# Encoder block on 8 cores: forget gates with channels on rows, bf16 in place of fp32 matmuls, recurrence interleaved anew, pool sums on GpSimd

### Which function is being tuned?

```python
q, k, v, g_out, f_low, p_in, xq, gates = split(h @ w_in)
f = f_low @ w_fu + b_f                        # rank 16 -> 512 channels
log_a = log_sigmoid(f) / 16
# recurrence over 64 chunks of 64 frames, 4 heads, state 128 x 256 per head
b = cumsum(log_a, within the chunk); b_end = b[last frame]
kt = k * exp(b_end - b); decay = exp(b_end)
state = decay * state + kt^T v                # every chunk
o = q state                                   # every frame reads the state at its chunk's end
o = rms_norm(o, per head) * silu(g_out)
pool = (trailing mean over 2/4/8/16 frames) - frame, then a 128x128 map for each of 4 groups
y_a = o @ w_up_gla; y_b = pool @ w_up_pool; y_c = attention(xq, mem) @ w_up_xattn
y = (sigmoid gates . (y_a, y_b, y_c)) @ w_o
```

### Which lines change?

- The forget values are computed with channels on rows (128 channels x 512 frames). Both factors are split into three bf16 parts that stand on 128 rows of one product, with term selectors in the constants (`c_part`); the bias is added by VectorE.
- The sums within chunks are made by a VectorE scan over a 65-column layout in which a zero column resets each chunk, and the decays are exponentials of its first columns. No fp32 product is left.
- Keys are projected with channels on rows, scaled there, and turned by 16 transposes in each half, in two groups of eight.
- The order of the slabs changes: keys before the second half of the values, and the pool and memory branches before the recurrent branch for all of D_MODEL.
- In chunks 0 to 3 two output-gate projections stand between update and read; in chunks 4 to 7 one branch output (12 products) does, and one follows it. The head norms are made in two halves of 256 frames; the norm's gain is applied when VectorE takes the outputs from PSUM.
- The window sums of the pool move from VectorE to GpSimd, between its weight loads, as two-operand additions and a separate scaling.

The core of the diff, in the order GpSimd, TensorE, ScalarE, VectorE:

```diff
+            def window_sums(u, g):
+                pool.wait_ge(act_done, A["p", u, g])
+                if u == 0 and g == 0:
+                    pool.wait_ge(const_in, 16 * 6)
+                n = 16 + U
+                src = pT_ext[:, g, :]
+                for s in range(g + 1):
+                    w = 1 << s
+                    dst = (plA, plB)[s % 2]
+                    if s:
+                        pool.wait_ge(pool_done, G["window", u, g, s - 1])
+                    elif g:
+                        pool.wait_ge(pool_done, G["mixed", u, g - 1])
+                    pool.tensor_tensor(out=dst[:, 2 * w - 1:n], in0=src[:, 2 * w - 1:n], in1=src[:, w - 1:n - w],
+                                       op=ALU.add).then_inc(pool_done, G.tick("window", u, g, s))
+                    src = dst
+                other = (plA, plB)[(g + 1) % 2]
+                pool.wait_ge(pool_done, G["window", u, g, g])
+                pool.tensor_scalar(out=other[:, 16:n], in0=src[:, 16:n], scalar1=0.5 ** (g + 1), scalar2=0.0,
+                                   op0=ALU.mult, op1=ALU.add).then_inc(pool_done, G.tick("mean", u, g))
+                if u == 0:
+                    pool.wait_ge(pool_done, G["mean", u, g])
+                    pool.tensor_tensor(out=other[:, 16:32], in0=src[:, 16:32], in1=invc[:, g, :], op=ALU.mult).then_inc(
+                        pool_done, G.tick("mean", u, g))
+                pool.wait_ge(pool_done, G["mean", u, g])
+                pool.tensor_tensor(out=mixedT[:, g, :], in0=other[:, 16:n], in1=pT_ext[:, g, 16:n],
+                                   op=ALU.subtract).then_inc(pool_done, G.tick("mixed", u, g))
...
-                    mk = mm(bk[0][0:16, :], wflow[:, k, :], hT[:, k, c0:c0 + U], k == 0, k == 7)
+                    mk = mm(bk[0][:], wflow[:, k, :], hT[:, k, c0:c0 + U], k == 0, k == 7)
...
-                    mm(bk[bank][:], flow_aug[0:17, b * 128:(b + 1) * 128], wfu_aug[0:17, :], True, True).then_inc(
+                    mm(bk[bank][:], wfu[:, b * 128:(b + 1) * 128], fparts, True, True).then_inc(
...
-                def sums(b, bank):
-                    mm(bk[bank][:], emat[:], la[:, b, :], True, True).then_inc(pe_done, P.tick("cum", u, b))
-                    for hh in range(4):
-                        mk = mm(bk[6][:, b * 8 + hh * 2:b * 8 + (hh + 1) * 2], la[:, b, hh * 128:(hh + 1) * 128], ind[:],
-                                True, True)
-                    mk.then_inc(pe_done, P.tick("dec", u, b))
+                def keys_t(p, bank):
+                    for b in (2 * p, 2 * p + 1):
+                        for hh in range(4):
+                            mk = pe.transpose(psum16((4 + bank) % 8)[:, ((b % 2) * 4 + hh) * 128:((b % 2) * 4 + hh + 1) * 128],
+                                              ktT[:, hh, b * 128:(b + 1) * 128], identb[:])
+                    mk.then_inc(pe_done, P.tick("ktr", u, p))
...
+                wv, iv = next_slab()
+                pe.wait_ge(*slot_fill(iv))
+                pe.wait_ge(dve_done, V["ktT", u, 1])
+                project_t(5, wv, 0, "v", 0, 1)
+                probs_t(3, 2)
+                pe.wait_ge(dve_done, V["ktT", u, 2])
+                project_t(4, wv, 1, "v", 1, 1)
+                after("av", u, 1)
+                read_memory(3, 3)
+                pe.wait_ge(dve_done, V["ktT", u, 3])
+                project_t(7, wv, 2, "v", 2, 1)
+                keys_t(0, 0)
+                after("av", u, 2)
+                keys_t(1, 1)
                 after("v", u, 0, 1)
-                project_t(7, wv, 3, "v", 3, 1)
+                project_t(5, wv, 3, "v", 3, 1)
                 P["slab used", iv] = P.n
-                read_memory(2, 1)
-                wk, ik = next_slab()
-                pe.wait_ge(*slot_fill(ik))
-                after("v", u, 1, 1)
-                project_t(5, wk, 0, "k", 0)
-                probs_t(3, 2)
-                after("av", u, 1)
-                sums(0, 0)
-                after("v", u, 2, 1)
-                project_t(4, wk, 1, "k", 1)
-                read_memory(3, 3)
-                after("av", u, 2)
-                sums(1, 1)
-                after("v", u, 3, 1)
-                project_t(7, wk, 2, "k", 2)
-                after("mult", u, 0)
-                sums(2, 0)
-                after("mult", u, 1)
-                sums(3, 1)
-                pe.wait_ge(dve_done, V["kt", u, 0])
-                project_t(5, wk, 3, "k", 3)
-                P["slab used", ik] = P.n
+                after("PT", u, 3)
                 pool_map(0, 2)
                 after("av", u, 3)
                 pool_map(1, 3)
-                pe.wait_ge(dve_done, V["kt", u, 1])
-                pool_map(2, 4)
-                pe.wait_ge(dve_done, V["kt", u, 2])
-                pool_map(3, 7)
+                pool_map(2, 6)
+                after("v", u, 1, 1)
+                pool_map(3, 4)
...
+                            if c == 0:
+                                after("kt", u, hh // 2)
+                            elif c == 4:
+                                after("rso", u, 0, hh // 2)
                             else:
-                                after("pm", u, hh // 2)
-                        mk = mm(bk[2 * (c % 2) + hh // 2][:, (hh % 2) * 256:(hh % 2 + 1) * 256],
+                                pe.wait_ge(dve_done, V["st32", u, c - 1, hh + 1])
...
+                def head_squares(half):
+                    pe.wait_ge(dve_done, V["st32", u, 4 * half + 3, 3])
+                    after("osq", u, 4 * half + 3)
+                    for hh in range(4):
+                        for e in range(2):
+                            mk = mm(bk[hh // 2][:, (hh % 2) * 256:(hh % 2 + 1) * 256].rearrange("p (b t) -> p b t", b=2),
+                                    ones_bf[:], osq[:, 2 * half:2 * half + 2, 2 * hh + e, :], e == 0, e == 1)
+                        if hh % 2:
+                            mk.then_inc(pe_done, P.tick("oss", u, half, hh // 2))
...
+                def up(n):
+                    src, nk = ((mixedT, 4), (xqT, 4), (mixedT, 4), (xqT, 4), (sgT, 8), (sgT, 8))[n // 4]
+                    jj = n % 4
+                    bz, by = (4, 6, 3)[n % 3], (5, 7)[n % 2]
+                    if jj == 0:
+                        upslabs[n // 4] = next_slab(), next_slab()
+                    (wrg, ig), (wru, iu) = upslabs[n // 4]
+                    if n < 2:
+                        after("sg", u, 4 + 2 * n)
+                    elif n == 2:
+                        pe.wait_ge(dve_done, V["oT", u, 3])
+                    else:
+                        after("sig", u, n - 3)
+                    if jj == 0:
+                        pe.wait_ge(*slot_fill(ig))
...
+                for c in range(4):
+                    update(c)
+                    output_gate(2 * c)
+                    output_gate(2 * c + 1)
+                    read_state(c)
+                head_squares(0)
+                up(0)
+                up(1)
+                for c in range(4, 8):
+                    update(c)
+                    up(2 * c - 6)
+                    read_state(c)
+                    up(2 * c - 5)
+                head_squares(1)
+                for n in range(10, 24):
+                    up(n)
...
+                act.activation(out=fparts, in_=bk[0][:], func=AF.Copy).then_inc(act_done, A.tick("flow", u))
...
+                def decays(hh):
+                    act.wait_ge(dve_done, V["sum", u, hh])
+                    act.activation(out=lsum[:, hh, :], in_=lsum[:, hh, :], func=AF.Exp, scale=-1.0 / 16).then_inc(
+                        act_done, A.tick("mult", u, hh))
...
+                def chunk_sums(b):
+                    dve.wait_ge(dve_done, V["la", u, b])
+                    dve.wait_ge(dve_done, V["edges", u])
+                    dve.tensor_tensor_scan(out=lsum[:, b, ::-1], data0=mask[:, ::-1], data1=lsum[:, b, ::-1], initial=0.0,
+                                           op0=ALU.mult, op1=ALU.add).then_inc(dve_done, V.tick("sum", u, b))
...
+                def keys(hh, bank):
+                    dve.wait_ge(pe_done, P["k", u, hh])
+                    dve.wait_ge(act_done, A["mult", u, hh])
+                    dve.tensor_tensor(out=ktT[:, hh, :].rearrange("p (c t) -> p c t", c=8),
+                                      in0=bk[bank][:].rearrange("p (c t) -> p c t", c=8),
+                                      in1=lsum65[:, hh, :, 1:65], op=ALU.mult).then_inc(dve_done, V.tick("ktT", u, hh))
...
+                dve.tensor_tensor(out=frest[64:128, :], in0=bk[0][64:128, :], in1=fparts[64:128, :],
+                                  op=ALU.subtract).then_inc(dve_done, V.tick("flow rest", u))
+                dve.wait_ge(dve_done, V["flow rest", u])
+                dve.tensor_copy(out=fparts[64:128, :], in_=frest[64:128, :]).then_inc(dve_done, V.tick("flow mid", u))
+                dve.memset(lsum65[:, :, :, 64], 0.0).then_inc(dve_done, V.tick())
```

(191 more changed lines are left out.)

324 lines of the change are left out of this document (119 added, 205 removed).

### What does the profiler show before the change?

The page is one execution under the profiler, slowest core; times in us unless marked ns, Lnnn a source line. Parts: engine busy times, 40 slices in busy tenths (PEclk is TensorE's granted clock), DMA queues, the critical chain, the costliest instruction groups (busy, mean ns, idle before and its releaser), DMA issues.

```text
span 3347.2 us, 47047 instructions; the slowest of 8 cores (3329.5 to 3347.2 us)
## 1 busy us (share of the span) xinstructions
PE 3222.4 (96%) x16032; PEld 1519.9 (45%) x16352; DVE 1333.5 (40%) x1945; ACT 1250.1 (37%) x2433; POOL 194.6 (6%) x372
## 2 busy tenths in 40 slices
PE   5999989999999999999999999999999999999998
PEld 2444434444444444444444454544444444444443
DVE  2125545422412555541241255553133136565313
ACT  4115436322411545531241263543133136363313
POOL 0000000000000000000000000000000000000000
PEclk9999999999999999999999999999999999999999
DMA  9899982677533323232362333333244242423223
GB/s 201 194 229 193 192 229 85 168 187 182 173 135 120 142 94 142 94 133 89 116 213 80 139 120 115 126 119 115 76 168 154 73 160 83 163 89 133 100 75 140
DMA packets 76011, 463.24 MB, mean 138 GB/s; under 512 B 9073, under 2 KB 9457, under 8 KB 32130
## 3 DMA queue, kind: packets, MB, share of 16 engines
q0 software_dynamic: 52992, 354.61, 36.3%
q1 hardware_dynamic: 22786, 105.60, 8.9%
HBM read 445.65 MB, written 72.35 MB: 155 GB/s over the span
## 4 chain that ended last, share of the span: by engine, by line
PE 88%; issue 3%; DMA 3%; DVE 3%; ACT 3%; DVEq 0%; ACTq 0%; SPq 0%; POOL 0%; POOLq 0%
PE ps L479 86%; DVE state L1579 2%; PE ps L485 1%; DMA wring<-w_in 1%; ACT hbuf L1308 1%; DMA wring<-up_gla 1%; DMA xres<-x 0%; DMA wscr<-wring 0%; PE ps L761 0%; ACT state L1277 0%; ACT dump L1012 0%; ACT uT L1169 0%; DVE hbuf L1334 0%; ACT ps L1291 0%; ACT uT L1295 0%
## 5 line engine op out<-in xcount | busy, mean ns | idle before, releaser
L479 PE MATMUL ps<-hT,wring 128*128 128x512 bf16 x8247 | 1872.0, 380 | 24.4 <-ACT uT L1295 5.7
L479 PEld LDWEIGHTS ps<-hT,wring 128*128 128x128 bf16 x8448 | 818.0, 98 | 1013.1 <-issue 60.8
L479 PE MATMUL ps<-wring,uT 128*128 128x512 bf16 x3261 | 719.0, 379 | 3.5
L1399 DVE TENSOR_TENSOR uT<-satmp,ps 128x512 bf16<-128x512 f32 x352 | 241.8, 687 | 921.8 <-PE ps L479 874.3
L1054 ACT ACTIVATE satmp<-ps 128x512 f32<-128x512 f32 x352 | 209.7, 597 | 850.5 <-PE ps L479 846.7
L479 PEld LDWEIGHTS ps<-wring,uT 128*128 128x128 bf16 x3328 | 325.1, 98 | 389.3
L457 POOL DMA_DIRECT2D wring<-wscr x307 | 162.0, 528 | 2551.4 <-PE ps L479 2323.8
L1345 DVE TENSOR_TENSOR ybuf<-ps,gbuf 128x512 f32<-128x512 f32 x192 | 132.0, 691 | 396.1 <-ACT dump L1005 393.3
L1005 ACT ACTIVATE dump<-ps 128x512 bf16<-128x512 f32 x192 | 114.7, 598 | 457.4 <-PE ps L479 454.1
L479 PE MATMUL ps<-uT,wring 128*128 128x512 bf16 x1004 | 252.0, 382 | 9.3 <-DMA wring<-up_gla 4.4
L1301 ACT ACTIVATE satmp<-ps 128x512 f32<-128x512 f32 x192 | 113.8, 597 | 387.5 <-PE ps L479 139.4
(11 more groups left out here) (100 smaller groups left out, 1686.7 us busy)
## 6 DMA issues: line engine op xcount, KB each, us to landing
wring<-wscr POOLq DMA_DIRECT2D x245, 1024.0 KB, 5.9
wscr<-wring SPq DMA_DIRECT2D x47, 1024.0 KB, 14.4
wring<-w_in POOLq DMA_DIRECT2D x35, 1024.0 KB, 18.2
wring<-wscr POOLq DMA_DIRECT2D x28, 768.0 KB, 4.4
wring<-wscr POOLq DMA_DIRECT2D x34, 512.0 KB, 4.1
xres<-x SPq DMA_DIRECT2D x32, 512.0 KB, 7.5
y<-xres SPq DMA_DIRECT2D x32, 512.0 KB, 6.0
wring<-w_out POOLq DMA_DIRECT2D x8, 1024.0 KB, 14.4
```

The costliest lines, as they stand in the source:

```text
L479: return pe.matmul(out, lhsT=lhsT, rhs=rhs, start=start, stop=stop)
L1399: dve.tensor_tensor(out=uT[:, j, h * U:(h + 1) * U], in0=satmp[:, i % 2, :], in1=psb[(base + 2 * (i % 3) + 1) % 8][:], op=ALU.mult).then_i ...
```

### How long did it take before?

| quantity | before |
|---|---|
| time, median of three runs (lowest to highest) | 3389.99 us (3345.79 to 3902.8) |
| profiled execution, its own time | 3348.84 us |
| its span, slowest core (all cores) | 3347.2 us (3329.5 to 3347.2) |
| granted TensorE clock, all cores | 0.994 to 0.997 |
| TensorE matmuls busy | 3222.4 us, 96% |
| VectorE busy / ScalarE busy / GpSimd busy | 40% / 37% / 6% |
| share of the chain that ended last: TensorE / waiting for nothing shown / DMA / VectorE / ScalarE | 88% / 3% / 3% / 3% / 3% |
| state update on VectorE, 128x256, L1579 | 474 ns each, 4 a chunk |
| state copy to bf16 on ScalarE, 128x512, L1277 | 630 ns each, 2 a chunk |
| VectorE product with a PSUM bank, 128x512, L1603 | 686 ns each |
| late recurrence of one half, 2992 to 3022 us: TensorE / VectorE / ScalarE busy | 24.49 / 18.22 / 21.08 of 30 us |
| seven bf16 products of 512 columns in a row | start at 2985.32, next work starts at 2986.83 us |

### What happened to the run time?

The kernel needs nearly the same time, 0.42% less.

The changed kernel takes 3332.66 us (median of seven runs, lowest 3329.68), the kernel before 3346.57 us over its seven runs. The ratio is 0.9958, 95% interval 0.9942 to 0.9973: 14 us less (0.0042 x 3346.57), where 64 were forecast. Ratios leave disturbed runs out and so are not always the ratio of the medians.

What follows compares the result with a forecast made beforehand. The prediction took TensorE to set the time, busy for 96% of the span. From 3347 us, -69 for products, -33 for freed waits, +30 for new waits and +7 for window sums and gates gave 3282 us, between 3240 and 3345.

Steps and rivals of the forecast that it cites:

- Products removed, -69 us: TensorE: fp32 sums, decays and forget products removed, 83 us; bf16 products and transposes added, 7 us each; net -69 us.
- Waits for the state, -33 + 30: TensorE's state reads: 33 us of waiting freed; new waits, 3 us in chunk 4 and 1 later per half, +30.
- The clock, 0 us in the forecast: TensorE after its waits: the prediction named no clock change and gave no time for one.
- The rest, +7 us: Window sums on GpSimd, with no measured price, and the moved gates: 7 us added.
- the feared risk: Window sums on GpSimd, 18 instructions under some 24 us of TensorE work, might delay the pool maps.
- the rival: GpSimd over 1.8 us an instruction: each half waits 9 us or more before pool maps; about 3360 us; no separate chance.

### Why was the prediction wrong in size?

The forecast was 3282 us, 64 us less than before; the kernel takes 3332.66 us, 14 us less. Its sum had four terms: -69 for products, -33 for waits for the state that end, +30 for new ones, +7 for the rest.

**The main cause of the outcome.** The gain of the products was real and was given back mostly at one place of each mixer half. VectorE stood between TensorE's product for the state of chunk 4 and its read: it did two gate products and four pairs of norm products (5.6 us for the pairs) first. TensorE waited 5.1 us there in each of eight halves, and its granted clock was at half for some us after (0.50 until about 3009 us in the last half, where the wait ended at 3005.5). With the norm products moved behind the state update, and nothing else altered, the time falls by 47 us, to 0.9817 of before, the wait is 0.2 us and the eight products behind the read are back at full pace. That these 47 us come close to the miss of 50 (3333 - 3282) is partly chance: the forecast had already put 30 us of waits for the state into its sum. Of the miss this place makes some 22 us by the wait and 13 by the clock; the other waits are told below.

**Products removed, -69 us: right.** The fp32 products of the kernel before had no idle in front of them. With only the sums within chunks and the decays turned to bf16, the kernel before takes 38 us less, against 45 by the start-to-start times, and no wait for the state grows. In the change the stretch of the last half from the forget product to the first pool map, which holds all removed products and otherwise the same ones, is shorter by 6.4 us (61.9 to 55.5), although 2.7 us of new waits lie in it (0.41, 0.62 and 1.64, by the timeline); without them it would be 9.0 us, 72 in eight halves. The 3 us above the forecast lie within what one of its prices missed: it took 0.88 us for an fp32 forget product, and the kernel before shows 1.05 from start to start, 5 us more over 32:

```profile
2938.94 1.12 PE L479 MATMUL ps<-wfu_aug,uT 17*128 17x512 f32 x2
2939.99 1.90 PE L479 MATMUL ps<-hT,wring 128*128 128x512 bf16 x8
```

**Waits for the state, -33 + 30: the step that failed.** Chunks 0 to 3 stopped waiting and the later chunks wait 1 us in a half, as forecast. But the forecast had chunk 4 wait some 3 us, and it waits 5.6 (5.14 and 0.41). It held that only one gate product and two pairs of norm products would come after TensorE's second branch output; the first two pairs were thought to be done by then. They were not: in VectorE's program the first gate product stands in front of these pairs, and its sigmoid came at 2996.3 us on ScalarE, behind Ln, Exp and two table loads of 1.28 us each. VectorE idled 5.4 us and then did all of it in front of the update. Moving the first two pairs ahead of that gate alone took 2.3 us from the wait and 25 us from the time, so the late start is a part of the cause; moving all the pairs behind the update removes the wait although VectorE starts as late. The waits for the state became 52.5 us and not 30. The Trainium skill gives such a table load as about 1283 ns, and a drain of about 1380 ns on top (ScalarE: Activation LUTs, What ACT_TABLE_LOAD costs); this trace agrees with the load, 1283 ns on average over the loads of the kernel after, and shows no such drain: the load starts at 2994.99, when the Exp has ended, and the sigmoid at 2996.29.

**The clock, 0 us in the forecast.** After the wait the granted clock was at 0.50 while eight products of 512 columns took 3.11 us, and they take 1.72 at 1.00. With 22 extra products put into the idle stretch, and the state coming no earlier, the clock stayed at 1.00 and 13 us were won (an estimate of 4 to 22 by the intervals). That is the second part of the failed step: a wait was priced by its length alone. The Trainium skill tells of a gate that takes TensorE to half clock when it idles, with products of 512 columns 426.7 ns apart at half clock and 215.7 at full (TensorE: Matmul & The Clock Gate, Part 1); the trace agrees, with 215 ns at 1.00; at 0.50 the weight loads between the products start 0.42 to 0.43 us apart, and the mean over the eight is 389 ns, as the clock came back during the last.

**The rest, +7 us: too small.** The window sums on GpSimd, the feared risk, cost TensorE 1.6 us in all: an instruction takes 1.24 us on average (178 us over 144), not the 1.8 of the rival. But waits that the sum didn't name grew: for ScalarE's copies out of PSUM (17.9 us), its copies of the transposed input (14.5), the squares of the head norm (8.8), the forget values (3.3). In the kernel before the waits of this kind come to about 11 us. They are still there with the norm products behind the update, so they explain what that kernel might still gain, not its 47 us. No run took them out, so their price is argued from the waits alone.

The terms as now read (22 more for the state, 13 for the clock, 28 more for the rest) come to 63; less the 3 us more that the products gave, 60, over the miss of 50. The remaining 10 us have not been put down to anything.

### What carries over to other kernels?

When a recurrence is interleaved with other work, list for each engine all that stands in program order between the operand's arrival and the instruction that passes the state on, with the time at which each of these can start; one early instruction with a late operand (here a sigmoid behind a norm and two table loads) pushes everything behind it into the gap. Put the state update first and fill behind it, and price a wait of TensorE of several us by its length and by the products at half clock after it: here 5.1 us and then 1.4 us more for eight products.

### What was not expected of the hardware?

- Four fp32 products of only 2 columns took 0.81 us and four bf16 ones 0.10 us: a ratio of eight, while the wide product went from 0.91 to 0.22 us, a ratio of four. Each of the eight fp32 records has a weight load of 192 ns beside it; in bf16 the four have one of 96 ns each.
- VectorE and GpSimd slowed each other. A window sum on GpSimd (128 x 513 to 527, fp32) took 1.05 to 1.27 us when neither a scan nor a product by `rden` ran on VectorE at the same time, against 0.69 to 0.71 us for the same sum on VectorE before; VectorE's scan over 520 columns took 1.23 us when no such work ran on GpSimd. Side by side they took up to 2.10 and 2.20. The VectorE product of 128x1024 by `rden`, 1.22 to 1.23 us each time before, took up to 1.97 after.

Minimum, median and maximum in ns of that product, kernel before and kernel after:

```profile
L1484 DVE TENSOR_TENSOR uT<-uT,rden x32: 1224/1226/1227, 309.4 to 2976.9; 128x1024 bf16<-128x1024 f32 x32
```

```profile
L1584 DVE TENSOR_TENSOR uT<-uT,rden x32: 1224/1250/1969, 308.0 to 2959.0; 128x1024 bf16<-128x1024 f32 x32
```

A stretch of the last half, kernel after:

```profile
2947.34 1.24 DVE L1584 TENSOR_TENSOR uT<-uT,rden 128x1024 bf16<-128x1024 f32 x1 [0.17 <-DVE rden L1580]
2947.66 2.05 POOL L484 TENSOR_TENSOR uT<-ybuf 128x512 bf16<-128x512 f32 x1
...
2954.86 1.27 POOL L484 TENSOR_TENSOR uT<-ybuf 128x512 bf16<-128x512 f32 x1
```

The same GpSimd subtraction took 2.05 us when it started inside that VectorE product, and 1.27 when VectorE worked on operands in PSUM. Of the 64 scans and `rden` products on this core the 16 with none of GpSimd's sums beside them took 1.22 to 1.24 us, and every one over 1.3 us had one beside it; the products that read PSUM (L1591) kept 0.67 to 0.69 us beside them. TensorE's only wait in that stretch of the last half (2944.91 to 2970.70 us) was 0.22 us, so this cost the kernel next to nothing here.
